# Seven block products instead of eight for 25 of the 44 feature pairs of a SwiGLU pair, with the weight sums split between VectorE and GpSimd

## What was changed

For pairs 8 to 21 of SwiGLU 0 and 11 to 21 of SwiGLU 2, the product of a pair with 768 tokens is seen as a 2x2 block product: rows are `a` and `b`, the inner dimension is split in two halves of 4 blocks, and the tokens in two tiles of 384. Instead of eight block products (of 4 matmuls with 384 columns each) it does seven, of sums of blocks. The token sums (`tsum`, four for each half of the tokens) are made once for each SwiGLU by VectorE, while the plain pairs still run; the last one is written over a part of `hT`. The four weight sums of each pair (`ssum`) are made one pair ahead, two on VectorE and two on GpSimd, one of them in place in the weight slot. ScalarE now copies intermediate results out of PSUM (`r1`, `r5`, `r2`), takes both silus from SBUF, and VectorE adds (`c11`, `c12`, `c22`) and multiplies. The seventh product of a step (`P4`) is done in the middle of the next step, or for the last step inside the first `y` chunk. The loads of three broadcast rows, whose tiles now hold sums, move to the end of the pairs. `ada` from its third use on takes a fixed PSUM bank.

```diff
+FIRST7 = {0: 8, 2: 11}
+def steps7(L):
+    return 2 * (NJ - FIRST7[L])
+def group7(L, n):
+    return FIRST7[L] + n // 2, n % 2
...
     for j in range(8):
         on("hid", 0, j, 2)
-    for j in range(8, NJ):
-        for t in range(3):
-            on("hid", 0, j, t)
-        if j % 2 == 0 and j <= 18:
+        on("tsum", 0, j // 4, j % 4)
+        if j >= 6:
+            on("ssum", 0, j + 2)
+    for n in range(steps7(0)):
+        on("seven", 0, n)
+        j, p = group7(0, n)
+        if p and j % 2 == 0 and j <= 18:
             on("ada", j // 2 - 1)
+    on("last7", 0)
...
-    for j in [4 + i for i in range(7)] + [0, 1, 2, 3]:
+    for i, j in enumerate([4 + i for i in range(7)] + [0, 1, 2, 3]):
         on("hid", 2, j, 2)
-    for j in range(11, NJ):
-        for t in range(3):
-            on("hid", 2, j, t)
+        if i >= 3:
+            on("tsum", 2, (i - 3) // 4, (i - 3) % 4)
+        if i >= 9:
+            on("ssum", 2, i + 2)
+    for n in range(steps7(2)):
+        on("seven", 2, n)
+    on("last7", 2)
...
+        spare = [xn[:].rearrange("p a d -> p (a d)"), t1[:].bitcast(BF16), RA[:].bitcast(BF16), RB[:].bitcast(BF16), SS[0][:].bitcast(BF16), U[:, 33792:35840]]
+        junk32, Sf32 = junk[:].bitcast(F32), Sfbf[:].bitcast(F32)
+        t384 = tmp3[:].rearrange("p a e -> p (a e)").rearrange("p (a e) -> p a e", e=384)
+        held7 = {"r1": [t384[:, 0, :], t384[:, 1, :]], "r2": [t384[:, 2, :], t384[:, 3, :]], "r5": [junk32[:, 0:384], Sf32[:, 0:384]]}
+        def tsum_(p, i):
+            if i == 3:
+                return hT[:, 0:4, 768 * p + 384:768 * p + 768]
+            return spare[3 * p + i][:, 0:1536].rearrange("p (k t) -> p k t", t=384)
+        def ssum_(j, i):
+            return spare[3 * (j % 2) + i][:, 1536:2048].rearrange("p (k n) -> p k n", n=128)
...
+            def product(bank, before, left, right, ready, start, *names):
+                for k in range(4):
+                    for x in m.need("pe", *before, *ready):
+                        pe.wait_ge(*x)
+                    mm(ps[:, bank, 0:384], left(k), right(k), start and k == 0, k == 3, *(names if k == 3 else []), again=not start)
+            def half4(L, n, row, col):
+                w = W(("w1", L, group7(L, n)[0]))
+                return lambda k: w[:, (4 * col + k) * 256 + row * 128:(4 * col + k) * 256 + row * 128 + 128]
+            def tok4(L, n, row, col):
+                o_ = 768 * group7(L, n)[1] + 384 * col
+                return lambda k: hT[:, 4 * row + k, o_:o_ + 384]
+            def p4(L, n):
+                j, p = group7(L, n)
+                right = tsum_(p, 2)
+                done = [slots.free(("w1", L, j))] if p else []
+                product(n % 3, (), half4(L, n, 1, 1), lambda k: right[:, k, :], [("c22", L, n), ("tsum", L, p, 2)], False, ("P4", L, n), *done)
+            def seven(L, n):
+                j, p = group7(L, n)
+                name = ("w1", L, j)
+                S1, S2, S4 = (ssum_(j, i) for i in range(3))
+                T1, T2, T3 = tsum_(p, 0), tsum_(p, 1), tsum_(p, 3)
+                bx, before = banks.give(n % 3, 1, ("X", L, n), ("hlo", L, n))
+                product(bx, before, half4(L, n, 0, 0), tok4(L, n, 0, 0), [("w", name)], True, ("P1", L, n))
+                bz, before = banks.give(5 + n % 2, 1, ("Z", L, n), ("c11", L, n))
+                product(bz, before, half4(L, n, 0, 1), tok4(L, n, 1, 0), [], True, ("P2", L, n))
+                by, before = banks.give(3 + n % 2, 1, ("Y", L, n), ("c12", L, n))
+                product(by, before, lambda k: S1[:, k, :], lambda k: T1[:, k, :], [("ssum", L, j, 0), ("tsum", L, p, 0)], True, ("P5", L, n))
+                product(bx, (), lambda k: S2[:, k, :], lambda k: T2[:, k, :], [("ssum", L, j, 1), ("tsum", L, p, 1), ("r1", L, n)], False, ("P6", L, n))
+                if n:
+                    p4(L, n - 1)
+                product(by, (), lambda k: S4[:, k, :], tok4(L, n, 1, 1), [("ssum", L, j, 3), ("r5", L, n)], False, ("P3", L, n))
+                product(bx, (), half4(L, n, 1, 0), lambda k: T3[:, k, :], [("ssum", L, j, 2), ("tsum", L, p, 3), ("r2", L, n)], False, ("P7", L, n))
+            def last7(L):
+                b, before = banks.give(6, 2, ("y_ps", L, 0), ("y_read", L, 0))
+                for kk in range(4):
+                    for half in range(2):
+                        y_mm(L, 0, kk, half, b, before, False)
+                p4(L, steps7(L) - 1)
+                for kk in range(4, NJ):
+                    for half in range(2):
+                        y_mm(L, 0, kk, half, b, before, False)
+                banks.i = 2
...
+            def s12(L, n):
+                for w in m.need("act", ("c12", L, n)):
+                    a.wait_ge(*w)
+                r2 = held7["r2"][n % 2]
+                a.activation(out=r2, in_=r2, func=AF.Silu).then_inc(*m.up("act_tile", ("s12", L, n)))
+            def seven(L, n):
+                plain = [("hid", L, 7 if L == 0 else 3, 2), junk_by[0]] if n < 2 else []
+                x, y_ = ps[:, banks.at(("X", L, n)), 0:384], ps[:, banks.at(("Y", L, n)), 0:384]
+                for w in m.need("act", ("P1", L, n), *plain, *([("hlo", L, n - 2)] if n >= 2 else [])):
+                    a.wait_ge(*w)
+                a.activation(out=held7["r1"][n % 2], in_=x, func=AF.Copy).then_inc(*m.up("act_tile", ("r1", L, n)))
+                if n:
+                    s12(L, n - 1)
+                for w in m.need("act", ("P5", L, n), *([("hhi", L, n - 2)] if n >= 2 else [])):
+                    a.wait_ge(*w)
+                a.activation(out=held7["r5"][n % 2], in_=y_, func=AF.Copy).then_inc(*m.up("act_tile", ("r5", L, n)))
+                for w in m.need("act", ("P6", L, n)):
+                    a.wait_ge(*w)
+                a.activation(out=held7["r2"][n % 2], in_=x, func=AF.Copy).then_inc(*m.up("act_tile", ("r2", L, n)))
+                for w in m.need("act", ("c11", L, n)):
+                    a.wait_ge(*w)
+                r1 = held7["r1"][n % 2]
+                a.activation(out=r1, in_=r1, func=AF.Silu).then_inc(*m.up("act_tile", ("s11", L, n)))
...
+            def tsum(L, p, i):
+                lo, hi = slice(768 * p, 768 * p + 384), slice(768 * p + 384, 768 * p + 768)
+                free = [("b_ps", L, 7 if L == 0 else 3, 2) if p else ("b_ps", L, 7 if L == 0 else 10, 1)] if i == 3 else [("pre_ssq", L, 11), ("T_ps", L, 11)]
+                if L == 2:
+                    free += [("st_s", 21), ("Sfbf", 11), ("Sf", 11)]
+                for w in m.need("dve", *[("hT", L, c_) for c_ in range(6 * p, 6 * p + 6)], ("xn", L, 11), *free, *([("tsum", L, p, i - 1)] if i else [])):
+                    v.wait_ge(*w)
+                first, second = ((hT[:, 0:4, hi], hT[:, 0:4, lo]), (hT[:, 4:8, hi], tsum_(p, 0)), (hT[:, 4:8, lo], tsum_(p, 1)), (hT[:, 4:8, hi], hT[:, 0:4, hi]))[i]
+                v.tensor_tensor(out=tsum_(p, i), in0=first, in1=second, op=ALU.subtract).then_inc(*m.up("dve_tile", ("tsum", L, p, i)))
+            def ssum(L, j):
+                w = Wt[slots.num[("w1", L, j)] % NSLOT][:].rearrange("p (k h n) -> p k h n", h=2, n=128)
+                A11, A12, A21, A22 = w[:, 0:4, 0, :], w[:, 4:8, 0, :], w[:, 0:4, 1, :], w[:, 4:8, 1, :]
+                S1, S2, S4 = (ssum_(j, i) for i in range(3))
+                free = [("P4", L, 2 * (j - 2 - FIRST7[L]) + 1)] if j - 2 >= FIRST7[L] else [("xn", L, 11), ("T_ps", L, 11), ("tsum", L, 0, 0)]
+                if L == 2 and j - 2 < FIRST7[L]:
+                    free += [("st_s", 21), ("Sfbf", 11), ("Sf", 11)]
+                for x in m.need("dve", ("w", ("w1", L, j)), *free):
+                    v.wait_ge(*x)
+                v.tensor_tensor(out=S1, in0=A21, in1=A22, op=ALU.add).then_inc(*m.up("dve_tile", ("ssum", L, j, 0)))
+                for x in m.need("dve", ("ssum", L, j, 0)):
+                    v.wait_ge(*x)
+                v.tensor_tensor(out=S2, in0=S1, in1=A11, op=ALU.subtract).then_inc(*m.up("dve_tile", ("ssum", L, j, 1)))
+            def c22(L, n):
+                r5 = held7["r5"][n % 2]
+                for w in m.need("dve", ("P7", L, n), ("r5", L, n)):
+                    v.wait_ge(*w)
+                v.tensor_tensor(out=r5, in0=r5, in1=ps[:, banks.at(("X", L, n)), 0:384], op=ALU.add).then_inc(*m.up("dve_tile", ("c22", L, n)))
+            def mults(L, n):
+                j, p = group7(L, n)
+                for w in m.need("dve", ("s12", L, n), ("c22", L, n)):
+                    v.wait_ge(*w)
+                v.tensor_tensor(out=hidden[:, j, 768 * p + 384:768 * p + 768], in0=held7["r2"][n % 2], in1=held7["r5"][n % 2], op=ALU.mult).then_inc(*m.up("dve_tile", ("hhi", L, n)))
+                for w in m.need("dve", ("P4", L, n), ("s11", L, n)):
+                    v.wait_ge(*w)
+                v.tensor_tensor(out=hidden[:, j, 768 * p:768 * p + 384], in0=held7["r1"][n % 2], in1=ps[:, banks.at(("X", L, n)), 0:384], op=ALU.mult).then_inc(*m.up("dve_tile", ("hlo", L, n)))
```

(82 more changed lines are left out.)

## The computation

```python
D_MODEL = 1024
D_FF = ((8 * D_MODEL // 3 + 127) // 128) * 128        # 2816 = 22 x 128
def _swiglu(h, w1, w2):
    a, b = jnp.split(h @ w1, 2, axis=-1)
    return (jax.nn.silu(a) * b) @ w2

    hh = _rms(x, g_norm[0]) * (1 + mo(1)) + mo(0)
    x = x + 0.5 * mo(2) * _rms(_swiglu(hh, w_ffn1_in, w_ffn1_out), g_norm[1])
    hh = _rms(x, g_norm[2]) * (1 + mo(4)) + mo(3)
    y, Sf, Sb = _mixer(hh, ...)
    x = x + mo(5) * _rms(y, g_norm[3])
    hh = _rms(x, g_norm[4]) * (1 + mo(7)) + mo(6)
    x = x + 0.5 * mo(8) * _rms(_swiglu(hh, w_ffn2_in, w_ffn2_out), g_norm[5])
```

## Where the time went without the edit

| | before |
|---|---|
| median time | 1308.8 us |
| profiled execution, its own span | 1306.1 us |
| TensorE matmul busy | 1216.9 us (93%) |
| VectorE busy | 563.4 us (43%) |
| ScalarE busy | 363.0 us (28%) |
| GpSimd busy | 227.5 us (17%) |
| mean granted TensorE clock, cores 0 to 7 | 0.973 to 0.980 |
| DMA moved | 160.17 MB, of which the weight queue 97.66 MB |

### Profiler output for the unedited kernel

How to read it: one execution, slowest core, us unless ns; L and a number is a source line. 1 busy time by engine, 2 the same in 40 slices (tenths; PEclk the granted TensorE clock), 3 DMA queues, 4 the chain that set the end, 5 groups by cost and what they waited for, 6 DMA issues and landing times.

```text
span 1306.1 us, 17670 instructions; the slowest of 8 cores (1299.1 to 1306.1 us)
## 1 busy us (share of the span) xinstructions
PE 1216.9 (93%) x6321; PEld 578.9 (44%) x6321; DVE 563.4 (43%) x865; ACT 363.0 (28%) x545; POOL 227.5 (17%) x395
## 2 busy tenths in 40 slices
PE   5399999999999889988999997898999999999997
PEld 2244444444444435544444443453444444444443
DVE  3535122221453878946633386456545221212222
ACT  3333111111232435642211254253123211111111
POOL 2400111110112213322000143232112010000000
PEclk9599999999999989998999998999999999999999
DMA  8990799998228873244445359756995482231332
GB/s 151 220 201 20 125 172 171 165 144 186 98 97 180 188 169 76 65 81 82 80 71 91 71 188 184 154 102 121 167 188 121 97 143 49 49 52 46 128 113 96
DMA packets 44987, 160.17 MB, mean 123 GB/s; under 512 B 5779, under 2 KB 5979, under 8 KB 44894
## 3 DMA queue, kind: packets, MB, share of 16 engines
q0 software_dynamic: 27312, 97.66, 45.5%
q1 hardware_dynamic: 15862, 55.10, 14.0%
q10 hardware_dynamic: 1728, 6.29, 1.2%
HBM read 231.44 MB, written 25.24 MB: 197 GB/s over the span
## 4 chain that ended last, share of the span: by engine, by line
PE 80%; DVE 7%; DMA 4%; ACT 3%; issue 3%; POOL 2%; DVEq 0%; ACTq 0%; POOLq 0%; SPq 0%
PE ps L498 79%; DMA sb_U<-x_in 2%; DMA sb_W<-w_all 2%; PE ps L580 1%; DVE sb_Sb L1075 1%; DVE sb_bn L1112 1%; DVE sb_bn L1142 1%; ACT sb_xn L860 1%; DVE sb_U L1103 0%; DVE sb_t L995 0%; POOL sb_rst L1232 0%; ACT sb_Sfbf L852 0%; ACT sb_U L838 0%; DVE sb_Sa L1075 0%; DVE sb_U L1128 0%
## 5 line engine op out<-in xcount | busy, mean ns | idle before, releaser
L498 PE MATMUL ps<-sb_hT,sb_W 128*128 128x512 bf16 x2688 | 598.2, 381 | 6.7 <-ACT sb_hT L795 5.5
L498 PEld LDWEIGHTS ps<-sb_hT,sb_W 128*128 128x128 bf16 x2688 | 261.9, 98 | 319.0 <-issue 15.5
L498 PE MATMUL ps<-sb_W,sb_U 128*128 128x512 bf16 (+1 forms) x1312 | 286.4, 380 | 15.7 <-DMA sb_W<-w_all 14.5
L1034 DVE TENSOR_TENSOR sb_U<-sb_tmp,ps 128x512 bf16<-128x512 f32 x132 | 90.6, 687 | 321.0 <-PE ps L498 300.5
L498 PEld LDWEIGHTS ps<-sb_W,sb_U 128*128 128x128 bf16 x1312 | 130.1, 100 | 165.9 <-issue 18.3
L1221 POOL DMA_DIRECT2D sb_W<-w_all x186 | 100.4, 549 | 586.7 <-PE ps L498 563.7
L498 PE MATMUL ps<-sb_W,sb_hT 128*128 128x512 bf16 x768 | 178.2, 389 | 13.3 <-DVE sb_Sb L1075 5.1
L816 ACT ACTIVATE sb_tmp<-ps 128x512 f32<-128x512 f32 x132 | 78.9, 598 | 328.5 <-PE ps L498 320.6
L498 PEld LDWEIGHTS ps<-sb_W,sb_hT 128*128 128x128 bf16 x768 | 75.4, 100 | 104.1 <-issue 23.3
L1020 DVE SCALAR_TENSOR_TENSOR sb_t<-ps,sb_rst,sb_RG 128x1024 f32<-128x1024 f32 x35 | 44.9, 1284 | 147.5 <-POOL sb_rst L1232 146.8
L809 ACT ACTIVATE sb_junk<-ps 128x1024 bf16<-128x1024 f32 x35 | 35.8, 1024 | 197.0 <-PE ps L498 197.0
(11 more groups left out here) (134 smaller groups left out, 741.7 us busy)
## 6 DMA issues: line engine op xcount, KB each, us to landing
sb_W<-w_all POOLq DMA_DIRECT2D x186, 512.0 KB, 12.8
xs<-sb_xb SPq DMA_DIRECT2D x24, 512.0 KB, 2.9
sb_xb<-xs SPq DMA_DIRECT2D x24, 512.0 KB, 4.3
sb_U<-x_in SPq DMA_DIRECT2D x12, 512.0 KB, 23.0
sb_xb<-x_in SPq DMA_DIRECT2D x12, 512.0 KB, 5.2
y_out<-sb_xb SPq DMA_DIRECT2D x11, 512.0 KB, 2.9
sb_RG<-rows_s SPq DMA_DIRECT2D x7, 512.0 KB, 8.2
st_out<-sb_Sb ACTq DMA_DIRECT2D x6, 512.0 KB, 8.3
```

Source lines behind the costliest of these rows:

```text
L498: ins = pe.matmul(out, lhsT=lhsT, rhs=rhs, start=start, stop=stop)
L1034: v.tensor_tensor(out=hidden[:, j, t * 512:(t + 1) * 512], in0=tmp3[:, i, :], in1=ps[:, banks.at(("b_ps", L, j, t)), :], op=ALU.mult).then ...
```

## On the chip

The kernel now needs 1.3% less time.

The kernel after takes 1291.6 us, the median of 4 runs (1290.96 to 1295.3), against 1308.8 us before (the median of 4 runs too, 1308.01 to 1310.53): a ratio of 0.987 with a 95% interval of 0.9853 to 0.9887, 17.2 us faster. The forecast was 1284 us in a range of 1275 to 1301; the direction holds, and 7.6 us of the forecast gain of 24.8 us are missing. In the experiments some executions of the kernel before and of the kernels tried were disturbed, so there each kernel is judged by its ratio to the kernel before on the same chip, and a time "by the ratio" is 1308.8 us times it.

A forecast was written before the change was run, and what follows sets the result against it. The prediction took TensorE to bound the kernel where the change acts. From 1308.8 us it took 32.4 us for shorter pairs and added 3.5 us of waits and starts and 4 us for the weight queue: 1283.9 us, range 1275 to 1301.

The forecast's parts named there:

- TensorE sets the time, and seven of eight products shorten it: In the pairs of both SwiGLUs: TensorE is the bound; a pair falls from 10.36 to 9.07 us, 32.4 us over 25 pairs.
- The added work fits beside it: In each 4.53 us step of the changed pairs: VectorE needs at most 4.1 us and ScalarE 3.0 us, beside TensorE's path.
- The term of 3.5 us: Waits in the changed pairs: 0.1 us in each pair, 2.5 us in all, plus 1 us for the two starts.
- the row that it was sized by: The profile's 512-column row for VectorE, from which each VectorE operation in a step was put at most at 0.69 us.
- The weight queue is the other limit in the first SwiGLU: Towards SwiGLU 0's last pairs: weight slots come late and VectorE waits for one ahead of c22, 4 us.
- The way to a slower time: In all 50 steps: VectorE and GpSimd slow each other, c22 over 1.5 us late, about 1316 us; chance of slower 0.07.

## Afterwards

### Why the prediction was right in its direction and 7.6 us too low

**TensorE sets the time, and seven of eight products shorten it.** The prediction took 10.36 us for a pair from two slot issues, 9.07 us for seven eighths, and 32.4 us over 25 pairs. Measured: a pair of the second SwiGLU takes 9.11 us, two pairs of the first with a conditioning pass 19.29 instead of 21.82 us. That is 1.26 us per pair and 31.5 us in all. This step holds. A matmul of 384 columns costs 0.65 us for four, 162 ns each, against 10.36 / 48 = 216 ns for 512 columns, so the smaller tile loses next to nothing.

**The added work fits beside it.** The prediction allowed VectorE at most 4.1 us and ScalarE 3.0 us in a step (half a pair) of 4.53 us, and charged 0.1 us of waiting per pair and 1 us for the starts, 3.5 us in all. VectorE had 75.8 us in a stretch of 110 us, 3.1 us per step, and TensorE was busy for 20.00 of 20 us. The term of 3.5 us was too large: inside the pairs the trace shows no wait of TensorE for another engine. A weight sum on VectorE took 0.42 us and not the 0.69 us of the row that it was sized by.

**The weight queue is the other limit in the first SwiGLU, but not in the way that was forecast.** The prediction had slots come late towards the last pairs, with VectorE waiting for a weight slot ahead of a sum, and put 4 us on it. No pair waited. The wait came behind the pairs, in the first chunk of the second product, which uses eleven slots of 512 KB in 9.5 us: TensorE waited 7.7 to 9.8 us there on every core and ran part of the chunk at a granted clock of 0.50; the chunk took 11.2 us longer besides the product that was moved into it, and the next chunk 1.4 us. This is the step that failed, both in its place and in its size: 4 us forecast, 12.6 us measured on the core that was worked out. The range held because it was wide and because 3.5 us of the forecast losses never came; the sum does not contain the wait that cost the time.

**The main cause of the missing gain is the short window of the last w2 slots (those with the weights of the second product), shared with other loads.** A slot can be refilled only when TensorE frees it in the ring of twelve, so however idle the queue was earlier, the last seven start with the last conditioning pass. The batch behind that pass, in GpSimd's timeline of the kernel before:

```profile
278.62 2.11 POOL L1221 DMA_DIRECT2D sb_W<-w_all  x4 [0.45 <-PE ps L498]
```

That is 30.5 us ahead of the chunk (309.11), and one more slot was issued 1 us earlier. After, all five go at 272.53, 19.8 us ahead (292.32). Of the 10.7 us lost, 3.8 is the faster pairs (3 x 1.26), 3.8 the two sums that GpSimd makes ahead of the issue, with their wait for VectorE (23.6 us of lead with the issue put ahead of them), and the remaining 3.1 fits the seventh product, which releases its pair's slot only in the next step. The last slot of all, which no sum delays, shows that part in the traces: issued 9.7 us ahead of the chunk before (299.46) and 5.4 us after (286.96), 4.3 us less, of which one faster pair explains 1.3; it was not tried in a run of its own. In the same window lie three loads of x and two broadcast rows, as before, two more rows that the change moved there from 194 and 200 us, and the rope table, which started beside the chunk before as well. The runs show it:

- With seven products in the second SwiGLU alone the kernel took 1294.4 us (0.9885 of before), so the first SwiGLU's 14 pairs, worth 17.6 us, brought about 2 to 4 us.
- With half the bytes of the conditioning weights the DMA share from 190 to 270 us fell from 1.02 to 0.70, with the queue empty for a time some 20 us before the last slots were issued, and the wait stayed at 7.2 to 11.0 us. A queue that is too slow for the faster pairs, which the prediction rests on and which I held at first, is not the cause.
- With the three rows and the rope table loaded behind the first chunk the wait fell to 3.2 to 5.8 us (0.9831), with the slots issued ahead of the sums to 2.6 to 5.9 us on seven of eight cores (0.9835; the eighth still waited 9.1 us, for a reason that stays open), with both to 1.2 to 3.5 us (0.9813).
- With the x loads behind the first chunk as well the wait was 0, the clock stayed at 1.00, and the kernel took 1280.5 us (0.9772 of before, 1279.0 us by the ratio). That is 29.8 us of the 31.5 that the pairs save.

The Trainium skill says in "DMA: Bandwidth & Descriptors", section "Issuing engines are not separate DMA queues", that transfers started by SyncE, ScalarE or GpSimd run on the same 16 DMA engines and interleave. By that rule loads moved away on SyncE's queue leave more of these engines to GpSimd's; the trace agrees, with waits of 3.2 to 5.8 instead of 7.7 to 9.8 us once the rows were moved.

**The way to a slower time did not come.** The prediction feared that VectorE and GpSimd slow each other in every step, so that TensorE waits. VectorE is held up beside GpSimd's sums, by about 1 us in each pair (below), but off TensorE's path. The time given for that case, about 1316 us, does not follow from its own terms: 50 steps of 1.5 us on 1308.8 - 32.4 us would be about 1351 us.

### What to carry to other kernels

When the products that hide a weight ring get faster, check the place behind them where slots are used fastest: compare when its last slots can be issued at the earliest (as the ring frees them) with when they are needed, count every other load in that window, and expect no help from an idle queue earlier. Issue freed slots ahead of the elementwise work that shares the issuing engine, and put loads that nobody needs yet behind the burst. A DMA share of 1.0 during the pairs was no sign here that anyone would wait: with fewer bytes the share fell and the wait stayed.

### What the runs showed of the hardware

A VectorE multiplication with both inputs in SBUF took 2.7 times as long where it fell into a GpSimd sum. In the lines of the kernel after, 195 to 282 us (xcount | busy, mean ns), the same multiplication appears with its two alternating buffers, of which in this stretch the one falls into GpSimd's sums and the other does not:

```profile
L1185 DVE TENSOR_TENSOR sb_U<-sb_tmp,sb_junk 128x384 bf16<-128x384 f32 x10 | 15.1, 1506 | 0.2 <-DVE sb_tmp L1196 0.2
...
L1185 DVE TENSOR_TENSOR sb_U<-sb_tmp,sb_Sfbf 128x384 bf16<-128x384 f32 x9 | 5.0, 551 | 0.0
...
L1188 DVE TENSOR_TENSOR sb_U<-sb_tmp,ps 128x384 bf16<-128x384 f32 x18 | 9.9, 548 | 7.7 <-PE ps L531 7.7
```

One such place in the timeline of the same kernel:

```profile
184.07 1.15 POOL L1458 TENSOR_TENSOR sb_U<-sb_W,sb_Sa 128x512 bf16<-128x512 bf16 x1
184.15 1.48 DVE L1185 TENSOR_TENSOR sb_U<-sb_tmp,sb_junk 128x384 bf16<-128x384 f32 x1
```

The multiplication starts 0.08 us behind GpSimd's sum and ends 0.41 us behind its end, 1.48 us instead of 0.55; L1188, which reads one input from PSUM, keeps its 548 ns as a mean. The Trainium skill, "SBUF — State Buffer", section "Who interferes with whom", states that a VectorE instruction with two SBUF inputs contends with a GpSimd instruction that reads SBUF. The trace agrees, with 1506 against 551 ns.
